# Mixer projections in two 64-row tiles from fp32 weights, key rotation on GpSimd, and another order behind v, in a decoder layer on eight cores

## The chip, the cores and the metric

The kernel runs on the 8 cores of one Trainium2 chip. Each core works on 512 token columns, 80 of its own and 432 of the past that its own depend on, and passes no data to the others; behind the mixer's projections only the 80 own columns are left. The metric is the device time in microseconds of the slowest core.

## The reference, cut to what matters

One step of a decoder layer for a prompt of 512 tokens and 8 sample sequences of 4: a SwiGLU feed-forward (FFN1), a token mixer, a second feed-forward (FFN2), each behind an RMS norm with shift, scale and gate from a conditioning vector, and a final norm. All arrays are fp32. The change touches the mixer and the norm behind it:

```python
u, q, k, v, g = jnp.split(h @ w_in_mix, IN_SPLITS, axis=-1)
y_s5, h_re, h_im = s5_scan(u, ...)
y_s5 = jax.nn.gelu(y_s5)
glu_a, glu_b = jnp.split(y_s5 @ s5_w_glu, 2, axis=-1)
s5_out = glu_a * jax.nn.sigmoid(glu_b)
qh = rotary(q, pos); kh = rotary(k, pos) * (RET_DK ** -0.5)
ret, s_new = retention_chunked(qh, kh, vh, s0)
ret_out = jax.nn.silu(g) * head_norm(ret)
x = x + g2 * (jnp.concatenate([s5_out, ret_out], axis=-1) @ w_out_mix)
h = modulate(rmsnorm(x, norm_ffn2), sh3, sc3)
```

The widths: model 1024, S5 512, four retention heads of 128, mixer output 1024, FFN inner 2816.

## The kernel before, in words

Five engine programs are written out by hand, in a fixed order, with semaphores between them; an engine that waits holds up everything behind it in its own program, and SyncE (`block.sync`, L357) issues every DMA in one order.

Weights come in chunks of 128x2048 fp32 (1 MB) into ten places: three `raw`, four `late`, one `late_eighth`, two `more`. `mid_places` and `late_places` (L283) give each chunk's place, `used(c)` (L301) says what must be done before a place is loaded again, and `load_chunk(c)` (L375) waits for that on SyncE. The chunks of the mixer are u, k, q, v, g (two each, PU to PG), GLU (two), OUT (four); then FFN2 has 22 (UP2) and 11 (DOWN2). Between the first OUT chunk and the other three SyncE waits for `ssm_ready` and stores the S5 state (L422). Before chunk UP2 + 6 it waits for `snew_ready` and stores the retention state.

Most large products use a split: ScalarE writes a rounded high part of a chunk (`split_hi`, `split_out`, `split_late`), VectorE the difference (`split_lo`, and its own `split_out` and `split_late`), and TensorE makes three products, high by high, high by low and low by high (L1528, L1684, L1735). q, g and GLU are made without a split, from fp32 weights, each output tile of 128 rows by 80 own columns at once (`own_projection` L1587, L1648). The output projection is made with a split and with tokens as rows (`out_half`, L1676), so its result is copied (`read_rows`, L732), turned back by TensorE (`turn_rows`, L1691) and then added to x by VectorE (`residual`, L1282). `own_norm` (L1291) makes the norm, with TensorE's mean (`own_mean`, L1699) and ScalarE's square and root (`own_root`, L741).

The order around the change. TensorE: k projection with the past sums (L1511) and S5 inputs (L1498) between; q (L1605); v (L1609), whose last half needs the split of the second v chunk; the y product (L1619); the turned own keys; S from the rotated past keys and v (L1632, waits for `rope_done`); scores; GLU; o (L1657); new state (L1666); g (L1668); the normed o turned (L1672); output projection; the mean; FFN2. VectorE: past products, inputs turned (`turn_inputs`, L1103), split of v's first chunk, scan (L1162), split of v's second chunk, state rotation (L1171 to L1176), state copies for the store (L1178), k rotary, `rotate_k` for four tiles of past keys (L1181), q rotary, decays, y sum, own keys decayed (L1225), statistics of o (L1237) and its norm (L1248), mixer gates, new state, and then FFN2's splits. In FFN2 each hidden tile is made by VectorE (L1330) and turned by TensorE (`turn_hidden`, L1719) behind the second chunk that follows it. GpSimd does nothing between the norm ahead of the mixer and the head norm (L497).

The mixer's small arrays share one stretch of memory: `a_tab` (the scan's factors) lies in `vt`, so v's copies on ScalarE wait for the scan; after the change `kr_tmp` of the rotation lies behind it, also in `vt`.

## Time and profile before

| what | value |
|---|---|
| median of the runs | 683.32 us (lowest 682.82) |
| profiled execution, slowest core (7) | span 678.5 us; its own time is not listed, the median lies 4.8 us above the span |
| spans of the other cores | 674.9 to 678.4 us |
| TensorE busy | 639.8 us (94%) |
| VectorE busy | 540.5 us (80%) |
| ScalarE busy | 256.9 us (38%) |
| GpSimd busy | 197.0 us (29%) |
| DMA | 140.04 MB, mean 206 GB/s |

Times in all views are microseconds from the start of the span. PE is TensorE, PEld its weight loads, DVE VectorE, ACT ScalarE, POOL GpSimd, SP SyncE; an L number is a line of the kernel before. A duration in a timeline covers all instructions of the row, and one TensorE row's count has two entries for each fp32 product. A busy share is a mean over stages with different limits; idle time of an engine costs something only where another waits for it.

### The profile page before, as it was taken

The page shows a single profiled execution, that of the slowest core. Times are in us where ns is not written, and L with a number is a line of the kernel's source. Part 1 is how long each engine was busy: PE and PEld are TensorE (multiplying, and loading weights), DVE is VectorE, ACT ScalarE, POOL GpSimd, SP SyncE. Part 2 cuts the span into 40 slices and gives each one's busy share as a digit, 9 for nine tenths or more (in the row PEclk, how much of TensorE's full clock was granted, in tenths as well). Part 3 has the DMA queues.
Part 4 walks back from the last instruction along what each step waited for, and adds up shares of the span by engine and source line. Part 5 has one row for each costly group of instructions (what it writes and reads, how often), then busy time and mean ns, then how long its engine had stood idle before and what let it go on. Part 6 is the DMA issues. An engine that isn't in the chain of part 4 may idle for free.

```text
span 678.5 us, 8217 instructions; the slowest of 8 cores (674.9 to 678.5 us)
## 1 busy us (share of the span) xinstructions
PE 639.8 (94%) x3092; PEld 485.1 (72%) x3092; DVE 540.5 (80%) x796; ACT 256.9 (38%) x318; POOL 197.0 (29%) x278
## 2 busy tenths in 40 slices
PE   4799999999999899999999899999997897999995
PEld 0138888888887688888888689887885885666663
DVE  0358989999689899999997766567699677999983
ACT  1346234313212213131321445672221525777762
POOL 0000003999999999980000000250000000000000
PEclk9899999999999999999999999999999798999998
DMA  8995575769466665573845123322544839999940
GB/s 251 335 321 196 186 253 182 205 230 263 172 206 207 221 229 219 227 263 125 303 167 188 56 82 105 124 67 97 176 191 144 290 131 315 323 341 342 341 162 20
DMA packets 20631, 140.04 MB, mean 206 GB/s; under 512 B 2544, under 2 KB 2800, under 8 KB 5488
## 3 DMA queue, kind: packets, MB, share of 16 engines
q1 hardware_dynamic: 20592, 139.52, 61.2%
q8 instruction: 24, 0.39, 0.2%
q14 instruction: 15, 0.12, 0.1%
HBM read 138.61 MB, written 0.90 MB: 206 GB/s over the span
## 4 chain that ended last, share of the span: by engine, by line
PE 75%; DVE 12%; DMA 6%; issue 3%; ACT 2%; SPq 1%; DVEq 0%; ACTq 0%
PE acc L1371 26%; PE acc L1376 13%; PE acc L1735 7%; PE acc L1529 5%; DVE pn L787 4%; DMA late<-in_ada_pe 4%; PE acc L1738 3%; DMA raw<-in_down 3%; PE pn L1735 3%; PE acc L1409 2%; PE pn L1529 2%; PE acc L1684 2%; PE acc L1474 2%; DVE wlo L984 1%; PE acc L1391 1%
## 5 line engine op out<-in xcount | busy, mean ns | idle before, releaser
L787 DVE SCALAR_TENSOR_TENSOR pn<-ada,c_row 128x1024 f32<-128x1024 f32 x144 | 182.8, 1269 | 3.8 <-DMA ada<-in_ada 0.6
L1371 PE MATMUL acc<-hl,whi 128*128 128x512 f32 x672 | 164.3, 396 | 0.0
L1371 PEld LDWEIGHTS acc<-hl,whi 128*128 128x128 f32 x672 | 126.6, 188 | 30.9
L507 ACT ACTIVATE whi<-raw 128x2048 fp32r<-128x2048 f32 (+2 forms) x46 | 77.3, 1683 | 56.8 <-DMA raw<-in_down 40.2
L984 DVE TENSOR_TENSOR wlo<-raw,whi 128x2048 fp32r<-128x2048 f32 (+2 forms) x41 | 83.6, 2039 | 13.0 <-ACT whi L507 10.6
L1376 PE MATMUL acc<-hl,wlo 128*128 128x512 f32 x336 | 85.5, 396 | 0.0
L1371 PE MATMUL acc<-hid,whi 128*128 128x512 f32 x308 | 74.6, 397 | 2.1 <-ACT whi L507 2.1
L1376 PEld LDWEIGHTS acc<-hl,wlo 128*128 128x128 f32 x336 | 63.3, 188 | 15.4
L507 ACT ACTIVATE hid<-h 128x512 fp32r<-128x512 f32 x22 | 13.9, 632 | 154.1 <-DVE h L1008 154.1
L1371 PEld LDWEIGHTS acc<-hid,whi 128*128 128x128 f32 x308 | 57.9, 188 | 16.8 <-ACT whi L507 2.9
L488 POOL TENSOR_TENSOR hl<-h,hl 128x256 fp32r<-128x256 f32 (+1 forms) x16 | 12.6, 789 | 136.2 <-ACT hl L507 135.9
L1529 PE MATMUL acc<-whi,hl 128*128 128x512 f32 x128 | 40.6, 398 | 0.6 <-DVE prod L1112 0.6
L1376 PE MATMUL acc<-hid,wlo 128*128 128x512 f32 x154 | 38.7, 398 | 0.0
L1376 PEld LDWEIGHTS acc<-hid,wlo 128*128 128x128 f32 x154 | 28.7, 189 | 6.7
L473 POOL MEMSET epsm<- 128x4 f32 x1 | 0.1, 102 | 112.3 <-ACT s5pow L617 112.3
L524 ACT ACTIVATE tmp<-x 128x504 f32<-128x504 f32 x14 | 8.7, 622 | 52.4 <-DVEq L1032 31.8
L1529 PEld LDWEIGHTS acc<-whi,hl 128*128 128x128 f32 x128 | 23.8, 188 | 6.6 <-DVE prod L1112 1.0
L497 POOL TENSOR_TENSOR hrstd<-mv,epsm 80x4 f32<-80x4 f32 x1 | 0.2, 201 | 93.7 <-DVE mv L1240 93.7
L469 POOL TENSOR_TENSOR et<-u_o,k_o 128x4 f32<-128x4 f32 (+6 forms) x28 | 25.5, 911 | 2.2
L1409 PE MATMUL acc<-ada_pe,prm 128*2 128x512 f32 x32 | 15.3, 639 | 8.9 <-DMA ada_pe<-in_ada_pe 8.9
L1008 DVE TENSOR_TENSOR h<-tmp,acc 128x512 f32<-128x512 f32 x22 | 15.1, 687 | 10.1 <-PE acc L1376 7.3
L467 POOL TENSOR_TENSOR q_o<-et,s5pow 128x4 f32<-128x4 f32 (+6 forms) x28 | 22.5, 805 | 0.0
(365 smaller groups left out, 1084.2 us busy)
## 6 DMA issues: line engine op xcount, KB each, us to landing
ada<-in_ada SPq DMA_DIRECT2D x36, 1024.0 KB, 6.3
raw<-in_up SPq DMA_DIRECT2D x29, 1024.0 KB, 7.6
raw<-in_down SPq DMA_DIRECT2D x16, 704.0 KB, 6.8
raw<-in_proj SPq DMA_DIRECT2D x8, 1024.0 KB, 5.0
late<-in_up SPq DMA_DIRECT2D x8, 1024.0 KB, 11.3
ada_pe<-in_ada_pe SPq DMA_DIRECT2D x4, 1024.0 KB, 11.9
late<-in_ada_pe SPq DMA_DIRECT2D x4, 1024.0 KB, 27.3
more<-in_up SPq DMA_DIRECT2D x4, 1024.0 KB, 9.3
```

The lines of the kernel that those rows point to most:

```text
L467: st.mark(tt(ri, er, qi, ALU.mult))
L469: st.mark(tt(et[:, 0, s, n:2 * n], rr, ii, ALU.subtract))
L507: return fn(out, in_, ACT.Copy, scale=scale)
L787: ins = stt(out=junk, in0=ada[i % 2][:, k], scalar=1.0, in1=c_row[:, c], op0=ALU.mult, op1=ALU.mult, accum_out=mod[:, ADA_DVE[2 * i + k], ...
L984: tt(low(c)[:, at:n], buffer(c)[:, at:n], high(c)[:, at:n].bitcast(F32), ALU.subtract).then_inc(lo_ready, 1)
L1008: tt(h32[i % 2][:], tmp[i % 2][:], bank(n), ALU.mult).then_inc(freed_dve, 1)
L1371: mm(bank(n), w_of(whi[c % HI], t), rhs[:, t, part], start=(t == 0 and part == 0), stop=False)
L1376: ins = mm(bank(n), w_of(low(c), t), rhs[:, t, 0], start=False, stop=(t == tiles - 1))
L1409: ins = mm(acc[i // 2][0:NC_, i % 2], cs[:, k], ada_pe[slot][:, 512 * (k % 4):512 * (k % 4 + 1)], start=(k == 0), stop=(k == DT - 1))
L1529: ins = mm(to, hl[:, k, part, P * t:P * (t + 1)], w, start=(k == 0 and n == 0), stop=(k == DT - 1 and n == 2))
L1735: mm(to[0:OS], x_hl[:, part], whi_late[n % 4][:, at:at + 512], start=first and part == 0, stop=False)
L1738: ins = mm(to[0:OS], x_hl[:, 0], low(c)[:, at:at + 512], start=False, stop=last)
```

## The change

- q, g and GLU: each product of 128 output rows becomes two of 64 (`own_tile`).
- The output projection uses the fp32 weights as they are, in the same tiles, with output rows on the partitions (`out_part`): no split of OUT, no copy of rows, no turning. It is made in four parts: S5 half and retention half, each for two banks.
- The past keys are rotated by GpSimd (`rotate_k`), with six products a tile; v's copies on ScalarE wait for it.
- g is made right behind the y product. VectorE's new order behind the state rotation is: k rotary, y sum, q rotary, decays, state copies for the store. The GLU gate stands ahead of the statistics of o, and behind the split of the first FFN2 chunk on both engines. The new state's sums stand behind the norm and FFN2's fourth split; its store is ahead of chunk UP2 + 10.
- FFN2's first chunks have other places; the first two can be loaded without waiting for the output projection.
- TensorE makes six products that nothing reads ahead of the mean and nine behind it (`stay_busy`).

```diff
-        late_places = (7, 1, 8, 2, 0, 9, 3, 4, 5, 6)
+        late_places = (7, 6, 2, 0, 1, 8, 9, 3, 4, 5)
...
-                if c == UP2 + 6:
+                if c == UP2 + 10:
...
+            def rotate_k(t):
+
+                pool.wait_ge(kt_ready, t + 1)
+                if t == 0:
+                    pool.wait_ge(own_turned, 2)
+                k = kt[:, t].rearrange("p (h w d) -> p h w d", h=HEADS, w=2)
+                cos, sin = (cstv(n)[:, HEADS * HD * t:HEADS * HD * (t + 1)].rearrange("p (h d) -> p h d", h=HEADS)
+                            for n in ("rk_cos", "rk_sin"))
+                st.mark(tt(kr_tmp[:, 0], k[:, :, 0], cos, ALU.mult))
+                st.mark(tt(kr_tmp[:, 1], k[:, :, 1], sin, ALU.mult))
+                st.step(tt(kr_tmp[:, 2], k[:, :, 0], sin, ALU.mult))
+                st.mark(tt(k[:, :, 0], kr_tmp[:, 0], kr_tmp[:, 1], ALU.subtract))
+                st.step(tt(k[:, :, 1], k[:, :, 1], cos, ALU.mult))
+                st.step(tt(k[:, :, 1], k[:, :, 1], kr_tmp[:, 2], ALU.add))
+
+            pool.wait_ge(cst_in, 16)
+            for t in (1, 2, 3, 0):
+                rotate_k(t)
+            pool.sem_inc(rope_done, 1)
...
             act.wait_ge(tok_ready, 4)
             act.wait_ge(scanned, 1)
+            act.wait_ge(rope_done, 1)
             for t in range(4):
                 copy(vt[:, t], tok[t]).then_inc(v_ready, 1)
 
-            def split_out(i):
-
-                act.wait_ge(*arrived(OUT + i))
-                act.wait_ge(*((m_read, CT), (half_done, 3), (tok_ready, 4), (nf_ready, 1))[i])
-                copy(whi_out[i][:], buffer(OUT + i)[:]).then_inc(out_hi, 1)
             act.wait_ge(y_ready, 1)
             fn(y_o[:], y_o[:], ACT.Gelu_apprx_tanh).then_inc(gelu_ready, 1)
-            split_out(0)
-            split_out(1)
-
+            act.wait_ge(own_ready, 2)
+            fn(g_o[:], own4(pn0), ACT.Silu).then_inc(g_ready, 1)
+
+            def split_late(n):
+
+                if n >= CHUNKS - UP2:
+                    return
+                act.wait_ge(*arrived(UP2 + n))
+                if n >= 4:
+                    act.wait_ge(late_done, UP2 + n - 4 + 1 - GLU)
+                else:
+                    act.wait_ge(*((nf_ready, 1), (tok_ready, 4), (tok_ready, 4), (snew_done, 1))[n])
+                copy(whi_late[n % 4][:], buffer(UP2 + n)[:]).then_inc(hi2_ready, 1)
+            split_late(0)
             act.wait_ge(late_done, 1)
             act.wait_ge(s_done, 1)
             fn(sig[:], own4(own_a), ACT.Sigmoid).then_inc(sig_ready, 1)
-            split_out(2)
-            split_out(3)
-            act.wait_ge(own_ready, 2)
-            fn(g_o[:], own4(tok[1]), ACT.Silu).then_inc(g_ready, 1)
-
-            def split_late(n):
-
-                if n >= CHUNKS - UP2:
-                    return
-                act.wait_ge(*arrived(UP2 + n))
-                if n == 3:
-                    act.wait_ge(snew_done, 1)
-                else:
-                    act.wait_ge(late_done, (UP2 + n - 4 if n >= 4 else OUT + n) + 1 - GLU)
-                copy(whi_late[n % 4][:], buffer(UP2 + n)[:]).then_inc(hi2_ready, 1)
-            for n in range(2):
-                split_late(n)
-
-            def read_rows(j, end):
+            split_late(1)
+            split_late(2)
+            fn(rms[:, 0:1], eps_t[:], ACT.Sqrt)
...
-            st.mark(v.tensor_copy(ssm_out[:, :, :, 0:2], z[:, :, :, NS - 1:NS + GB:GB]))
-            v.tensor_copy(ssm_out[:, :, :, 2], z[:, :, :, OS - 1]).then_inc(ssm_ready, 1)
...
             rotary(k_o, swp_k, 1).then_inc(qd_ready, 1)
-            for t in range(4):
-                rotate_k(t)
-            dve.sem_inc(rope_done, 1)
+            st.step(tt(y_o[:], u_o[:], prmv("skip").unsqueeze(2).broadcast_to([P, CT, OS]), ALU.mult))
+            dve.wait_ge(y_done, 1)
+            tt(y_o[:], y_o[:], own4(pn1), ALU.add).then_inc(y_ready, 1)
             rotary(q_o, swp, 2).then_inc(qd_ready, 1)
             dve.wait_ge(qd_ready, 2)
             dec = cstv("qdec").rearrange("p (w h n) -> p w h n", w=2, h=HEADS)
             for w in range(2):
                 tt(q_dec[w][:], q_o[:], dec[:, w], ALU.mult).then_inc(qd_ready, 1)
-
-            dve.wait_ge(y_done, 1)
-            st.step(tt(y_o[:], u_o[:], prmv("skip").unsqueeze(2).broadcast_to([P, CT, OS]), ALU.mult))
-            tt(y_o[:], y_o[:], own4(pn1), ALU.add).then_inc(y_ready, 1)
-
-            def split_out(i):
-                dve.wait_ge(out_hi, i + 1)
-                tt(low(OUT + i)[:], buffer(OUT + i)[:], whi_out[i][:].bitcast(F32), ALU.subtract).then_inc(out_lo, 1)
+            st.mark(v.tensor_copy(ssm_out[:, :, :, 0:2], z[:, :, :, NS - 1:NS + GB:GB]))
+            v.tensor_copy(ssm_out[:, :, :, 2], z[:, :, :, OS - 1]).then_inc(ssm_ready, 1)
 
             dve.wait_ge(kturn, 1)
             for w in range(2):
                 kdec = cstv("kdec")[0:OS, HEADS * w:HEADS * (w + 1)].unsqueeze(2).broadcast_to([OS, HEADS, DK])
                 tt(ko[w][0:OS], tok[0][0:OS].rearrange("p (h d) -> p h d", h=HEADS), kdec, ALU.mult).then_inc(ko_ready, 1)
-            split_out(0)
+
+            def split_late(n):
+
+                if n < CHUNKS - UP2:
+                    dve.wait_ge(hi2_ready, n + 1)
+                    c = UP2 + n
+                    tt(low(c)[:], buffer(c)[:], whi_late[n % 4][:].bitcast(F32), ALU.subtract).then_inc(lo2_ready, 1)
             dve.wait_ge(s_done, 1)
             dve.wait_ge(s0_in, 16)
             tt(s0[:, 0], s0[:, 0], tok[2], ALU.add).then_inc(s_ready, 1)
             dve.wait_ge(sc_done, 1)
             tt(scm[0:OS], tok[1][0:OS, 0:HEADS * OS].rearrange("p (h n) -> p h n", h=HEADS),
                cstv("smask")[0:OS].rearrange("p (h n) -> p h n", h=HEADS), ALU.mult).then_inc(scm_ready, 1)
-            split_out(1)
+            split_late(0)
+
+            dve.wait_ge(sig_ready, 1)
+            dve.wait_ge(late_done, 2)
+            tt(mix[:, 0:CT], sig[:], own4(own_b), ALU.mult).then_inc(mixed, 1)
...
+            tt(mix[:, CT:DT], g_o[:], own4(tok[2]), ALU.mult).then_inc(mixed, 1)
...
+            residual(G2, tok[0:2], ((out_done, 1), (late_done, 4)), summed=False)
+            split_late(1)
+            residual(G2, (own_a, tok[3]), ((out_done, 2), (late_done, 6)))
...
+            own_norm(0, SC3, SH3, nf, 2, split_normed)
+            split_late(2)
+            split_late(3)
             dve.wait_ge(snew_done, 1)
...
+            def own_tile(bank, m, w, at, rhs, first, last):
+
+                for r in (0, P // 2):
+                    ins = mm(bank[r:r + P // 2, OS * m:OS * (m + 1)], w[:, at + r:at + r + P // 2], rhs, start=first, stop=last)
+                return ins
+
...
+                        ins = own_tile(bank, m, buffer(c), 512 * (k % 4) + P * m, nf[:, k], k == 0, k == DT - 1)
...
+            own_projection(PG, pn0)
...
+                        ins = own_tile(to, m, buffer(GLU + i), 512 * k + P * m, y_o[:, k], k == 0, k == 3)
...
-            own_projection(PG, tok[1])
+
+            def out_part(i, b):
+
+                pe.wait_ge(mixed, i + 1)
+                to = ((tok[0], tok[1]), (own_a, tok[3]))[i][b]
+                for m in range(4 * b, 4 * b + 4):
+                    for k in range(4 * i, 4 * i + 4):
+                        c = OUT + k // 2
+                        if m == 0 and k % 2 == 0:
+                            pe.wait_ge(*arrived(c))
+                        ins = own_tile(to, m % 4, buffer(c), D_MODEL * (k % 2) + P * m, mix[:, k], k % 4 == 0, k % 4 == 3)
+                ins.then_inc(out_done if b == 0 else late_done, 1 if b == 0 else 2)
+            out_part(0, 0)
 
             pe.wait_ge(on_ready, 1)
             for h in range(HEADS):
                 ins = nc.tensor.transpose(tok[2][:, OS * h:OS * (h + 1)], on[0:OS, h], ident[0:OS, 0:OS])
             ins.then_inc(onturn, 1)
-            pe.wait_ge(g_ready, 1)
-
-            def out_half(i, b):
-
-                pe.wait_ge(*((glu_ready, i + 1) if i < CT // 2 else (r_ready, 1)))
-                pe.wait_ge(out_hi, i + 1)
-                pe.wait_ge(out_lo, i + 1)
-                for s in range(2):
-                    at = D_MODEL * s + 512 * b
-                    for n, (part, w) in enumerate(((0, whi_out[i]), (1, whi_out[i]), (0, low(OUT + i)))):
-                        ins = mm(tok[b][0:OS], mix_hl[:, 2 * i + s, part], w[:, at:at + 512],
-                                 start=(i == 0 and s == 0 and n == 0), stop=(i == 3 and s == 1 and n == 2))
-                if b == 0 and i == 3:
-                    ins.then_inc(rows_done, 1)
-                if b == 1:
-                    ins.then_inc(late_done, 1)
-
-            def turn_rows(n, b):
-
-                pe.wait_ge(rows_ready, 2 * n + b + 1)
+            out_part(0, 1)
+            out_part(1, 0)
+            out_part(1, 1)
...
+            def stay_busy(n):
+
+                for _ in range(n):
+                    mm(tok[2][:, 0:P], ident, ident, start=True, stop=True)
+
+            stay_busy(6)
             own_mean(0)
+            stay_busy(9)
...
+                if i == 2:
+                    pe.wait_ge(snew_ready, 1)
```

## Rows read from the trace of the kernel before

**Rows 1.** TensorE's timeline behind v: start, duration (us), operation, count, [idle before <-releaser]
```profile
507.34 0.63 PE L1529 MATMUL acc<-whi,hl 128*128 128x512 f32 x2
...
519.28 1.39 PE L1619 MATMUL pn<-z,lc 128*32 128x80 f32 x64
...
527.88 6.72 PE L1632 MATMUL acc<-vt,kt 128*128 128x128 f32 x32 [5.74 <-DVEq L1207]
...
546.58 7.27 PE L1595 MATMUL acc<-nf,raw 128*128 128x80 f32 x64
...
554.37 0.69 PE L1684 MATMUL acc<-whi_c,mix_hl 128*80 128x512 f32 x2 [0.25 <-ACT g_o L717]
...
566.69 0.50 PE L1695 MATMUL acc<-prm,res_rows 80*128 80x80 f32 x4 [0.68 <-ACT res_rows L507]
...
572.65 3.67 PE L1735 MATMUL acc<-whi_c,nf_hl 128*80 128x512 f32 x8 [2.67 <-DVE nf_hl L1316]
```

**Rows 2.** Windows: busy us of each engine (instructions), TensorE's granted clock, DMA share, GB/s
```profile
526.00:528.00 2.00, 0.12 (x1) 0.12 (x1) 1.82 (x6) 0.00 (x0) 0.00 (x0) 0.50 1.03 313
...
534.00:536.00 2.00, 2.00 (x23) 2.00 (x22) 2.00 (x2) 1.98 (x2) 0.00 (x0) 1.00 1.01 406
```

**Rows 3.** VectorE's timeline around v and behind it, columns as in rows 1
```profile
491.58 2.29 DVE L984 TENSOR_TENSOR more_lo<-more,whi 128x2048 fp32r<-128x2048 f32 x1 [2.98 <-ACT whi L507]
493.80 0.48 DVE L1109 TENSOR_TENSOR prod<-acc,et 128x320 f32<-128x320 f32 x1
...
505.21 2.29 DVE L984 TENSOR_TENSOR more_lo<-more,whi 128x2048 fp32r<-128x2048 f32 x1
...
517.35 0.18 DVE L1179 COPY ssm_out<-z 128x32 f32<-128x32 f32 x1
...
527.92 0.49 DVE L1200 TENSOR_TENSOR q_o<-q_o,cst 128x320 f32<-128x320 f32 x1
...
531.10 1.28 DVE L1225 TENSOR_TENSOR ko<-acc,cst 80x512 f32<-80x512 f32 x2
...
544.99 0.89 DVE L1237 BATCH_NORM_STATS2 stat<-acc 80x6 f32<-80x128 f32 x4 [5.99 <-PE acc L1658]
...
547.72 1.36 DVE L1248 TENSOR_SCALAR on<-acc,mv,hrstd 80x128 f32<-80x128 f32 x4 [1.43 <-POOL hrstd L498]
```

**Rows 4.** The chain of waits in FFN2: start, duration (us), what
```profile
586.67 1.84 PE pn L1735 x8
```

**Rows 5.** TensorE's timeline, first past sums and the product behind them
```profile
459.31 1.15 PE L1511 MATMUL acc<-ut,lam_t 128*64 128x64 f32 x32
460.39 0.73 PE L1529 MATMUL pn<-whi,hl 128*128 128x512 f32 x2
```

**Rows 6.** ScalarE's timeline, one split
```profile
557.48 1.92 ACT L507 ACTIVATE whi_c<-late_eighth 128x2048 fp32r<-128x2048 f32 x1 [3.16 <-PE acc L1684]
```

**Rows 7.** GpSimd's timeline, two products ahead of v
```profile
434.73 1.62 POOL L488 TENSOR_TENSOR hl<-h,hl 128x256 fp32r<-128x256 f32 x2 [0.73 <-ACT hl L507]
```

**Rows 8.** Line L837 in 424 to 428 and 433 to 437: ns min/median/max
```profile
L837 DVE TENSOR_TENSOR h<-h,tmp x2: 424/425/426, 425.1 to 425.6; 128x256 f32<-128x256 f32 x2
...
L837 DVE TENSOR_TENSOR h<-h,tmp x2: 419/642/865, 434.4 to 434.9; 128x256 f32<-128x256 f32 x2
```

**Rows 9.** Lines by form, 106 to 303 (GpSimd busy) and 304 to 380 (idle)
```profile
L1008 DVE TENSOR_TENSOR h<-tmp,acc 128x512 f32<-128x512 f32 x12 | 8.2, 687 | 6.0 <-PE acc L1376 5.6
...
L1008 DVE TENSOR_TENSOR h<-tmp,acc 128x512 f32<-128x512 f32 x6 | 4.1, 687 | 2.4 <-issue 2.2
```

**Rows 10.** SyncE's timeline, output chunks and the first FFN2 chunk
```profile
520.31 2.51 SPq L389 DMA_DIRECT2D late<-in_out  x3
522.87 0.77 SPq L389 DMA_DIRECT2D late_eighth<-in_up  x1
```

**Rows 11.** DMA issues in 519 to 545: count, size, us to landing
```profile
late_eighth<-in_up SPq DMA_DIRECT2D x1, 1024.0 KB, 16.1
```

**Rows 12.** VectorE's timeline, the first hidden product of FFN2
```profile
582.93 0.41 DVE L1330 TENSOR_TENSOR res_rows<-res_rows,acc 80x256 f32<-80x256 f32 x1
```

More of the change, by code:

```diff
@@ L382, in load_chunk @@
                     sp.wait_ge(m_done, CT)
-                elif place(c) == 6:
-                    sp.wait_ge(late_done, UP2 - GLU)
                 elif place(c) >= RAW:
@@ new lines, in residual @@
+            def residual(g, banks, done, summed=True):
+                for b in range(2):
+                    dve.wait_ge(*done[b])
+                    t = slice(4 * b, 4 * b + 4)
+                    for c, cols in parts:
+                        st.mark(tt(gs[:, t, cols], own4(banks[b])[:, :, cols], mod[:, g + 4 * b:g + 4 * b + 4, c:c + 1].broadcast_to([P, 4, cols.stop - cols.start]), ALU.mult))
+                    st.wait()
+                    ins = tt(xo[:, t], xo[:, t], gs[:, t], ALU.add)
+                    if summed:
+                        ins.then_inc(xo_sum_ready, 1)
+                    else:
+                        st.mark(ins)
```

136 lines of the change are left out of this document (41 added, 95 removed).

## The prediction

> **What bounds the kernel now.** I read the timeline of TensorE first. Up to the y product at 519.28, behind the v projection, it works without a gap that matters. Then [rows 1]: it idles 5.74 us for VectorE until 527.88, S runs 6.72 us, GLU, o and the new state follow to 546.58, g takes 7.27, the output projection starts at 554.37, the turned residual at 566.69, and FFN2 at 572.65 after 2.67 us of waiting for the norm. The view by windows tells why S is long: the granted clock was 0.50 (1.2 GHz) in the window behind the idle time, and 1.00 (2.4 GHz) at 534 [rows 2]. The timeline of VectorE tells what was waited for: the last state copy ends at 517.53, and the rotations fill the time up to the q rotary at 527.92 [rows 3]. In FFN2 TensorE goes from chunk to chunk; the fifth starts at 586.67 in the chain of waits [rows 4]. So the change is worth what it brings FFN2's start forward from 572.65, plus what it does to the first FFN2 chunks.
>
> **The change part by part.**
>
> *Tiles of 64 rows.* g has 32 fp32 products, 128 wide with 80 columns. The past sums have the nearest narrow form, 64-row tiles with 64 columns: 16 products from 459.31 to 460.39, so 0.135 us for a pair; their duration of 1.15 exceeds their spacing by 0.07 [rows 5]. With this taken off, a product of g costs (7.27 - 0.07) / 32 = 0.225, and the y product, in 32-row tiles with 80 columns, 1.32 / 8 = 0.165 for a set of four [rows 1]. A pair at 80 columns lies between 0.135 and 0.225 (no gain); I take 0.165, the row with the same columns. A projection of 32 pairs is then 5.3 us for 7.2. The output projection is 64 pairs, 10.6 us in four parts of 2.65, for 11.6 now (554.37 to 566.0, where the wait ahead of the turning begins). It drops four splits of 1.92 us on ScalarE [rows 6] and four of 2.29 on VectorE [rows 3].
>
> The Trainium skill, TensorEngine Tiling (Array Packing), section Overview, promises up to 2x for an output dimension of at most 64. By it a pair would be 0.112, an estimate, and the 48 pairs on the end path would bring 2.5 us more. Rows 5 bear out a gain, but a smaller one.
>
> *GpSimd rotates the keys.* VectorE loses 24 products: of the 10.4 us from 517.53 to 527.92 all but the k rotary's three of 0.49 [rows 3], 9.0 us. GpSimd gets 24 products of 128x256, some 0.72 to 0.8 each (two in 1.62 with a short wait) [rows 7]: 18 us alone, from 488.7, when the keys are copied. Only v's copies at 519 need it, so its own time is hidden. But it runs beside VectorE. A VectorE product of 128x256 with both inputs in SBUF takes 425 ns alone and 865 beside such a GpSimd product [rows 8], 0.44 us more. With one input in PSUM nothing is lost: FFN1's product of 128x512 takes 687 ns with and without GpSimd [rows 9]. From 491.58 to 517.2 VectorE has 21 instructions of the first kind: two splits, four sums of the turned inputs, the entry, two scans, twelve products of the state rotation. Of the 24 GpSimd products some four fit into the 2.98 us for which VectorE waits ahead of 491.58 and five beside the two groups of four PSUM products from 493.80 [rows 3]; 15 are left: 15 x 0.44 = 6.6 us. The bounds are 0 and 24 x 0.72 = 17.3. Eight of the 15 lie ahead of the end of v's second split (505.21 + 2.2). That split has no slack: the second half of v starts at 507.34 [rows 1]. So v ends 3.5 us later, at 522.8, the state rotation at 523.8 and the y product at 524.4.
>
> *New order behind v.* VectorE goes on with the k rotary (1.4), the y sums, the q rotary and the decays (together 3.2, as from 527.92 to 531.10) and only then the state copies (0.3): 528.7, where it was 517.53 [rows 3]. SyncE waits for these copies between the first output chunk and the other three, and every FFN2 chunk queues behind. They were issued from 520.31 on, now from 529.3. The first FFN2 chunk was issued at 522.87 [rows 10] and landed after 16.1 us, at 539.0 [rows 11], the last of five chunks, 18.7 us behind 520.31. One of the five is now issued earlier; with a fifth of some 17 us of transfer less it lands 15.3 us behind 529.3, at 544.6.
>
> That chunk is new on the path: its split stands ahead of sigmoid on ScalarE and ahead of the GLU gate on VectorE, and the statistics of o stand behind the gate. High part 1.92 (546.5), low part 2.25 (548.8), gate 0.45 (549.2), statistics to the normed o 4.1 (544.99 to 549.08) [rows 3]: 553.3. TensorE alone would be sooner. Between S's end and g lie 12.0 us now (534.6 to 546.58), of which GLU has 7.2 and the new state 1.7 (from 544.9); so y 524.4, g 5.3, k turned 0.5, S at full clock 16 x 0.225 = 3.6, GLU 5.3, the rest 4.8: 543.9, with o ready at 542.2. It idles five us for the gate. If its clock falls as in rows 2, the first output part runs at S's pace of 6.72 / 16 = 0.42 for 128 columns, so 0.26 a pair, 4.2 us, beside the statistics, and some 0.5 us of half clock are left behind them. Then the transposes 0.45, three parts of 2.65 and that 0.5: 562.2.
>
> *Behind the output projection.* The residual reads the banks directly. From the end of the last transpose, 567.1, to FFN2 are 5.5 us [rows 1]; the same steps follow 562.2: FFN2 at 567.7, 4.9 us earlier. The six unread products (1.4 us) lie under the residual and its square, the nine (2.0) under root, reciprocal and the first normed tiles, within the 2.67 us of waiting; without that cover they cost their length. They keep the clock up: the first chunk's eight products took 3.67 us, the fifth's 1.84. Four chunks and a turn took 14.0 us; with 2 x 2.8 for the third and fourth, the first two took 8.3, and at full clock, held up by the norm's tiles, some 6.0. But the new-state sums (2.7, four of 128x512) now stand behind the fourth split on VectorE. The first hidden product began at 582.93 [rows 12], 10.3 us behind FFN2's start, and now comes at 13.0. TensorE turns it behind the fourth chunk, 11.7 us after the start, waits until 13.5, and starts the fifth chunk at 13.7 for 14.0: 0.3 gained. The store of the state now holds the eleventh chunk back until 10.9 us behind the start; I set up to 0.5 at the end for that, against the 0.3.
>
> **The sum.** 678.5 - 4.9 + 0.1 = 673.7 for the span. Between span and median (683.32) lie 4.8 us, so 678.5.
>
> **Rivals.**
>
> *No collision.* If GpSimd disturbs nothing, v ends at 519.2, y at 520.6, the state copies at 523.8, and all behind moves along by 4.9: 673.6. For it: rows 9; against it: rows 8. The Trainium skill, Advanced Engine Details and Errata, section VectorE Performance Modes, says that GpSimd and VectorE's two-port modes block each other, and its table gives fp32 products no such mode. By that rule this case would hold; rows 8 disagree.
>
> *The chunk does not decide.* If it lands by 538, the statistics follow o: 542.2 + 4.2, transposes, 7.9: 554.8, FFN2 at 560.3, 671.1; with no collision as well some 667. For it: fewer chunks in flight can land sooner. Against it: SyncE's order, and four chunks that need their transfers.
>
> *The rotation blocks VectorE throughout (slower).* If each of the 24 stands in the way for its whole 0.72, the state copies come 10.7 us later still: 689.2. It ends above the kernel before from 4.8 us beyond the forecast's 6.6, that is 11.4 of delay, 0.48 a product if all collide. Against it: rows 9 and the wait at 491.58.
>
> *The tiles do not work side by side.* At 0.225 a pair the three parts cost 2.9 more, 681.4; if each tile cost a whole product, 13.7 more, 692.2. Rows 5 speak against both.
>
> **How the numbers follow.** Forecast 0.48 (675 to 683), no collision 0.20 (670 to 676), chunk not deciding 0.17 (664 to 672), blocked throughout 0.09 (684 to 700), tiles 0.06 (681 to 697). A measurement of this kernel tells about 2% from no change: 669.7 and 697.0. Below lie most of the third case and some of the second, 0.20; above 0.05; between 0.75. The range 667 to 687 leaves out a part of the third and most of the slower cases.
>
> **What would show it.** Pairs at 0.165; GpSimd busy from 489 to 520, the state rotation ending near 524, v near 523; the state copies near 529 and the output chunks issued behind them; ScalarE waiting for the first FFN2 chunk until about 545 and TensorE idle ahead of the output projection; FFN2 from 568 at full clock, with one wait of 2 us at the first turned hidden tile. It is wrong if FFN2 starts before 562 or after 574, or if VectorE's products from 491 to 517 keep their length.

## The result and the profile after

The changed kernel takes 686.47 us (median of 6 runs, 685.24 to 687.86), the kernel before 682.82 beside it; the ratio on record is 1.0061, 95% interval 1.004 to 1.0083. The forecast was 678.5, so the sign was missed: 3.7 us more instead of 4.8 less, at the upper end of the range. The profiled execution took 686.09, with a span of 684.1. All times here leave out slow executions, in which a die runs at a lower granted clock and takes 4% or more longer (738.87 us in one of the kernel before).

The metric is the slowest core, and the cores' spans are read first:

```profile
core 0: 675.8 us, clock 0.978
core 1: 679.1 us, clock 0.976
core 2: 682.0 us, clock 0.976
core 3: 671.8 us, clock 0.978
core 4: 674.0 us, clock 0.978
core 5: 684.1 us, clock 0.971
core 6: 680.0 us, clock 0.978
core 7: 673.2 us, clock 0.983
```

Before, they lay between 674.9 and 678.5. Now cores 0, 3, 4 and 7 end at 671.8 to 675.8, around the 673.7 of my sum, and their neighbours 1, 2, 5 and 6 at 679.1 to 684.1: in each pair (0 and 1, 2 and 3, 4 and 5, 6 and 7) one core trails. Over the timed runs the mean of the eight spans rose from 676.6 to 678.0, the difference within a pair from 2.9 to 7.5, and the slowest core's distance from the mean from 3.3 to 3.8 (three sets of runs) to 6.5.

TensorE's timeline on core 5 (columns as in [rows 1]):

```profile
528.15 0.80 PE L1604 MATMUL pn<-z,lc 128*32 128x80 f32 x32 [1.26 <-DVEq L1187]
528.88 4.65 PE L1570 MATMUL pn<-nf,raw 128*64 128x80 f32 x128
...
533.93 3.74 PE L1619 MATMUL acc<-vt,kt 128*128 128x128 f32 x32
...
555.97 0.80 PE L1570 MATMUL acc<-mix,more 128*64 128x80 f32 x8 [8.57 <-DVE mix L1229]
...
567.13 1.88 PE L1570 MATMUL acc<-mix,late 128*64 128x80 f32 x48 [1.54 <-issue]
...
574.96 2.36 PE L1719 MATMUL acc<-whi_c,nf_hl 128*80 128x512 f32 x8 [0.62 <-DVE nf_hl L1289]
...
588.59 0.36 PE L1708 MATMUL acc<-prm,res_rows 80*128 80x80 f32 x2 [2.02 <-DVE res_rows L1310]
588.74 2.58 PE L1719 MATMUL pn<-whi_c,nf_hl 128*80 128x512 f32 x8
591.12 1.91 PE L1722 MATMUL pn<-wlo,nf_hl 128*80 128x512 f32 x4
```

Against [rows 1]: g takes 4.65 us for 7.27, so (4.65 - 0.07) / 32 = 0.143 a pair, worked as the prediction worked its 0.225; S takes 3.74 for 6.72. The idle time ahead of S is gone; in its place stand 8.57 us ahead of the output projection, which VectorE's GLU gate (`mix`) ends, and 2.02 at the first turned hidden tile. The gate came late because the first FFN2 chunk did. SyncE, ScalarE and VectorE on core 5:

```profile
533.04 0.35 SPq L422 DMA_DIRECT2D out_ssm<-ssm_out  x1
533.51 1.30 SPq L388 DMA_DIRECT2D late<-in_out  x3
534.86 1.59 SPq L388 DMA_DIRECT2D late_eighth<-in_up  x1
```

```profile
551.28 1.91 ACT L526 ACTIVATE whi_c<-late_eighth 128x2048 fp32r<-128x2048 f32 x1 [17.27 <-DMA late_eighth<-in_up]
```

```profile
499.49 0.93 DVE L1125 TENSOR_TENSOR z<-prod 128x320 f32<-128x320 f32 x1
...
505.52 6.41 DVE L1172 TENSOR_TENSOR_SCAN z<-a_tab,zero,z 128x1280 f32<-128x1280 f32 x2
...
514.54 1.35 DVE L1181 TENSOR_TENSOR rot<-z,et 128x640 f32<-128x640 f32 x1
...
527.21 0.82 DVE L1186 TENSOR_TENSOR z<-z,rot 128x640 f32<-128x640 f32 x1
...
532.71 0.21 DVE L1205 COPY ssm_out<-z 128x64 f32<-128x64 f32 x1
...
553.23 2.29 DVE L1218 TENSOR_TENSOR late_eighth_lo<-late_eighth,whi_c 128x2048 fp32r<-128x2048 f32 x1 [14.44 <-ACT whi_c L526]
```

The stages, each from one mark in TensorE's timelines to the next, as means over the eight cores of one profiled execution of each kernel; the forecast's column is worked from its own steps on core 7:

| stage | before | forecast | after | change |
|---|---|---|---|---|
| to q's start (code not changed) | 488.4 | 0 | 489.1 | +0.8 |
| q's start to the y product | 30.5 | +3.5 | 33.4 | +2.9 |
| y product to S | 8.6 | -1.2 | 7.8 | -0.9 |
| S to the output projection | 25.7 | -7.5 | 20.7 | -5.0 |
| output projection to FFN2 | 18.3 | +0.2 | 18.8 | +0.6 |
| FFN2 to the last turned residual | 96.4 | +0.1 | 97.6 | +1.2 |
| from there to the end | 9.0 | 0 | 10.2 | +1.1 |
| sum (of unrounded steps) | 676.8 | -4.8 | 677.5 | +0.7 |

In the forecast's column the y product starts where v ends, at 522.8. From S to the output projection the leading cores (0, 3, 4, 7) take 18.1 to 20.5 us, the trailing ones 22.0 to 22.8. From q's start to FFN2 the forecast had 567.7 - 488.8 = 78.9; the leading cores take 78.9 in the mean, the trailing ones 82.5. Core 5, which sets this execution's time, also began q at 492.79, 4.0 behind core 7 of before; the last core's start of q lies anywhere from 488.8 to 492.2 in the twelve experiments, whose code is the same up to there, so I don't put this down to the change. Its 7.6 us above the forecast are then 4.0 at q's start, 3.3 from there to FFN2 and 3.2 behind that, less 2.8 that the forecast had added too much between span and time.

Why a core trails is seen in the windows of TensorE's clock and DMA (columns as in [rows 2]), core 4 first, then its neighbour 5:

```profile
530.00:535.00 5.00, 5.00 (x106) 4.92 (x107) 1.08 (x2) 0.00 (x0) 0.00 (x0) 1.00 0.99 403
535.00:540.00 5.00, 4.94 (x77) 4.68 (x74) 0.00 (x0) 0.00 (x0) 0.00 (x0) 1.00 1.02 401
540.00:545.00 5.00, 1.64 (x15) 1.45 (x13) 0.97 (x1) 2.89 (x2) 0.00 (x0) 1.00 1.01 295
```

```profile
530.00:535.00 5.00, 5.00 (x117) 4.91 (x113) 3.78 (x11) 2.19 (x3) 0.00 (x0) 1.00 0.11 36
535.00:540.00 5.00, 5.00 (x84) 4.92 (x85) 1.50 (x3) 0.00 (x0) 0.00 (x0) 1.00 0.83 269
540.00:545.00 5.00, 5.00 (x102) 4.91 (x99) 0.00 (x0) 0.00 (x0) 0.00 (x0) 1.00 1.00 311
...
550.00:555.00 5.00, 0.00 (x0) 0.00 (x0) 1.77 (x1) 3.69 (x4) 0.00 (x0) 0.50 0.99 321
```

Core 4 issues its chunks from 527.4, moves 403 GB/s while core 5 is still held, and has its first FFN2 chunk 14.7 us behind the first of these issues. Core 5 follows at 533.5 with some 270 to 310 GB/s beside a busy neighbour and needs 17.8. Behind it the clock is at 0.50 (1.2 GHz) after 8.57 us without a product. The Trainium skill, HBM Reference, section Specifications (TRN2), says that the two cores of a domain share its bandwidth, about 358 GB/s each when both stream and about 425 for one alone. The trace has the shape, with lower numbers (403, and 269 to 321). The other traces agree: in the 13 in which this chunk is the last of these issues, the core of a pair that issues later waits longer in 51 of 52 pairs; other ways of pairing the eight cores give 30 to 49 of 52. What the two share isn't shown by a run.

### The profile page after: what moved, and what is told of

It is laid out like the page before. It is cut to its first block, busy times and chain, and to the rows that moved or that the text cites. A ratio compares the mean times of both kernels' runs of the same rounds, so it can differ in the third digit from the quotient of the medians.

```text
span 684.1 us, 9042 instructions; the slowest of 8 cores (671.8 to 684.1 us)
## 1 busy us (share of the span) xinstructions
PE 637.2 (93%) x3514; PEld 483.5 (71%) x3514; DVE 530.5 (78%) x767; ACT 249.4 (36%) x312; POOL 227.6 (33%) x302
## 4 chain that ended last, share of the span: by engine, by line
PE 70%; DVE 14%; DMA 9%; issue 3%; ACT 2%; SPq 1%; DVEq 0%; ACTq 0%
PE acc L1351 26%; PE acc L1356 13%; PE acc L1719 5%; PE acc L1509 5%; DVE pn L797 4%; DMA late<-in_ada_pe 3%; PE pn L1719 3%; DMA raw<-in_down 3%; PE acc L1722 3%; PE acc L1389 2%; DMA late_eighth<-in_up 2%; PE pn L1509 2%; PE acc L1570 2%; PE acc L1454 2%; DVE wlo L994 1%
## 5 line engine op out<-in xcount | busy, mean ns | idle before, releaser
L1351 PE MATMUL acc<-hid,whi 128*128 128x512 f32 x308 | 76.2, 403 | 2.1 <-ACT whi L526 2.1
L526 ACT ACTIVATE hid<-h 128x512 fp32r<-128x512 f32 x22 | 13.9, 633 | 149.4 <-DVE h L1018 149.4
L1356 PE MATMUL acc<-hid,wlo 128*128 128x512 f32 x154 | 40.2, 411 | 0.0
L1509 PEld LDWEIGHTS acc<-whi,hl 128*128 128x128 f32 x128 | 23.7, 188 | 12.1 <-issue 4.3
L543 ACT ACTIVATE tmp<-x 128x504 f32<-128x504 f32 x14 | 8.7, 622 | 54.6 <-DVEq L1042 33.4
L468 POOL TENSOR_TENSOR et<-u_o,k_o 128x4 f32<-128x4 f32 (+6 forms) x28 | 24.1, 861 | 2.2
L466 POOL TENSOR_TENSOR q_o<-et,s5pow 128x4 f32<-128x4 f32 (+6 forms) x28 | 24.2, 866 | 0.0
L1389 PE MATMUL acc<-ada_pe,prm 128*2 128x512 f32 x32 | 16.2, 670 | 8.6 <-DMA ada_pe<-in_ada_pe 8.6
L469 POOL TENSOR_TENSOR et<-q_o,swp 128x4 f32<-128x4 f32 (+6 forms) x28 | 22.5, 802 | 0.0
```

The costliest lines, as they stand in the source:

```text
L466: st.mark(tt(ri, er, qi, ALU.mult))
L468: st.mark(tt(et[:, 0, s, n:2 * n], rr, ii, ALU.subtract))
L469: st.step(tt(et[:, 1, s, n:2 * n], ri, ir, ALU.add))
L526: return fn(out, in_, ACT.Copy, scale=scale)
L1351: mm(bank(n), w_of(whi[c % HI], t), rhs[:, t, part], start=(t == 0 and part == 0), stop=False)
L1356: ins = mm(bank(n), w_of(low(c), t), rhs[:, t, 0], start=False, stop=(t == tiles - 1))
```

## The experiments

Each is an edit of the changed kernel or of an experiment before it. Times in one table, details below; ratios are to the kernel before in the same set of runs, with 95% intervals.

| edit | us | ratio | interval | within a pair |
|---|---|---|---|---|
| changed kernel | 686.47 | 1.0061 | 1.004 to 1.0083 | 7.5 |
| e1: S5 state stored later | 679.97 | 0.9953 | 0.9937 to 0.9969 | 5.3 |
| e2: no rotation at all | 679.41 | 0.9944 | 0.9926 to 0.9963 | 7.0 |
| e3: new-state sums early | 680.56 | 0.9971 | 0.9955 to 0.9988 | 5.7 |
| e4: e1 + gate first | 675.63 | 0.9888 | 0.9866 to 0.9909 | 3.6 |
| e5: e4 + sums in two waits | 672.10 | 0.985 | 0.9821 to 0.9879 | 2.8 |
| e6: e5 + unread products ahead of v | 669.75 | 0.9817 | 0.9802 to 0.9832 | 3.3 |
| e7: q 128 rows wide | 682.62 | 1.0002 | 0.9986 to 1.0019 | 5.2 |
| e8: e5 + rotation on VectorE | 673.75 | 0.9874 | 0.9843 to 0.9905 | 3.9 |
| e9: e8 + unread products | 669.02 | 0.9812 | 0.9771 to 0.9852 | 3.0 |
| e10: e6 without those at the norm | 670.25 | 0.9835 | 0.9802 to 0.9868 | 2.6 |
| e11: e6, output 128 rows wide | 673.03 | 0.9884 | 0.9844 to 0.9925 | 3.7 |
| e12: first FFN2 chunk issued first | 678.53 | 0.9938 | 0.991 to 0.9967 | 4.5 |

### The late chunk: e1, e4, e12

e1 moves the wait for the S5 state behind five loads:

```diff
-            sp.wait_ge(ssm_ready, 1)
-            sp.dma_start(a["ssm"], ...).then_inc(stored, 16)
             for c in range(OUT + 1, CHUNKS):
+                if c == UP2 + 2:
+                    sp.wait_ge(ssm_ready, 1)
+                    sp.dma_start(a["ssm"], ...).then_inc(stored, 16)
```

> Changed kernel, but SyncE stores the S5 state ahead of chunk UP2 + 2 and no longer between the first output chunk and the other three, so that five chunks don't wait for the state copies. Theory (the hold on SyncE sets when the first FFN2 chunk lands): the three output chunks are issued behind v, at 526.3 on a core with the profiled core's times and not at 533.5; with the same 17.8 us from there to the landing, the chunk is there at 544.1 and not at 551.3, VectorE's GLU gate comes 7.2 us earlier, TensorE idles 1 to 2 us and not 8.6 ahead of the output projection, and the time falls from 686.5 by 6 to 9 us, to 677 to 681. Rival one (the two cores of a pair share what brings the chunks, and the chunk lands when that has room): the issue moves up by 7 us, the landing by less than 2, the time stays above 684. Rival two (VectorE's and ScalarE's chain behind o decides): the chunk lands earlier, but the normed o moves by less than 3 us, 683 to 685.

e4 also moves that chunk's split: behind sigmoid on ScalarE, and on VectorE behind the normed o:

```diff
-            split_late(0)
             dve.wait_ge(sig_ready, 1)
...
             ins.then_inc(on_ready, 1)
+            split_late(0)
             dve.wait_ge(onturn, 1)
```

> As the kernel with the later store of the S5 state, and in addition the split of the first FFN2 chunk stands behind sigmoid on ScalarE and behind the normed o on VectorE, so that neither the GLU gate nor the statistics wait for that chunk. Theory (the chunk was on the path only by this order): the gate follows GLU by 0.9 us, near 543.7 on a core with the profiled core's times, the statistics follow o (545.4), the normed o is done at 549.6 and not at 559.9, the output projection runs at full clock from its start, FFN2 starts 10 to 11 us earlier than in the changed kernel; the time 674 to 677. Rival one (transfers decide, chunk for chunk): FFN2 waits for its first chunks instead, and the gain over the later store alone is below 1 us. Rival two (the instruction order costs elsewhere: the split now stands ahead of the retention half's gate on VectorE): the gain over the later store alone is 1 to 2 us, 677 to 679.

e12 leaves all orders as in the changed kernel but one:

```diff
+            load_chunk(UP2)
             sp.wait_ge(ssm_ready, 1)
...
-            for c in range(OUT + 1, CHUNKS):
+            for c in (c for c in range(OUT + 1, CHUNKS) if c != UP2):
```

> Changed kernel, but SyncE issues the first FFN2 chunk right behind the first output chunk, ahead of the store of the S5 state and of the other three output chunks. All other orders stay. Theory (the chunk is late because it is the fifth behind the hold): it is issued some 1.5 us behind the start of the y product and not 8.7, lands within 8 us of that, the GLU gate follows GLU, 10 us behind S and not 20; the other three output chunks land about 15 us behind S, where the output projection starts; FFN2 5 to 7 us earlier, 679 to 681. Rival one (what was late is now an output chunk): TensorE waits for them in the output projection, and the time stays above 683. Rival two (the trailing core of a pair gets its chunks late in any order): the landing moves by less than 3 us on these cores, 683 to 686.

SyncE and ScalarE of e1, on its slowest core:

```profile
524.10 2.78 SPq L388 DMA_DIRECT2D late<-in_out  x3
526.93 0.44 SPq L388 DMA_DIRECT2D late_eighth<-in_up  x1
```

```profile
544.75 1.91 ACT L527 ACTIVATE whi_c<-late_eighth 128x2048 fp32r<-128x2048 f32 x1 [13.28 <-DMA late_eighth<-in_up]
```

The issues are 6.8 us earlier against the y product (means over the cores), the landing only 3.2, as it now takes 20.0 us and not 16.4: the loads meet those of the neighbour. So rival one, the shared source, was right for half of the way. The time fell by 6.5 all the same, inside the range given: the mean of the spans by 4.4, the rest by cores that differ less. TensorE still waits for the gate, 2.1 us in the mean (6.8 in the changed kernel). In e4 the chunk lands as late (12.1 us behind S, 12.8 in e1), but nothing waits for it. VectorE of e4:

```profile
540.70 0.49 DVE L1229 TENSOR_TENSOR mix<-sig,acc 128x320 f32<-128x320 f32 x1 [4.86 <-PE acc L1571]
...
547.43 2.28 DVE L1219 TENSOR_TENSOR late_eighth_lo<-late_eighth,whi_c 128x2048 fp32r<-128x2048 f32 x1
```

The gate waits for TensorE's GLU, 10.1 us behind S and no longer 20.2, and the pair's difference is back at 3.6. e12 reaches the same from the other end: ScalarE has the chunk at 534.31 on the slowest core, and it lands 2.0 us behind S in the mean, the gate comes 9.8 behind S, FFN2 32.8 (39.5 in the changed kernel, 32.6 in e4), and that order alone is worth 7.9 us:

```profile
534.31 1.91 ACT L527 ACTIVATE whi_c<-late_eighth 128x2048 fp32r<-128x2048 f32 x1 [2.13 <-DMA late_eighth<-in_up]
```

So the chunk was on the path by its place in two queues, SyncE's and ScalarE's; either move takes it off.

### The collision: e2, e7, e8

e2 drops the 24 GpSimd products, so its keys stay unrotated and its outputs are not those of the reference:

```diff
-            pool.wait_ge(cst_in, 16)
-            for t in (1, 2, 3, 0):
-                rotate_k(t)
+            pool.wait_ge(kt_ready, 4)
+            pool.wait_ge(own_turned, 2)
             pool.sem_inc(rope_done, 1)
```

> Changed kernel without the rotation of the past keys on any engine: GpSimd only passes on the word that the keys are copied, so S is made from unrotated keys. All else stays. Theory (VectorE's products beside GpSimd's cost 0.4 to 0.6 us more each, and v waits for VectorE): VectorE's products of 128x256 between the keys' copy and the state rotation take 0.43 to 0.50 us again, the state rotation ends 6 to 7 us earlier against the start of the q projection, so do the state copies and the landing of the first FFN2 chunk, and the time falls by 5 to 7 us to 679.5 to 681.5. Rival one (v is bound by TensorE, its waits for VectorE only moved): the state rotation ends within 2 us of where it did, 684.5 to 686.5. Rival two (the chunk lands when the transfers have room): the state copies come 6 us earlier, the landing less than 2, 684 to 686.

VectorE of e2, core 5, the same three kinds of rows as above:

```profile
492.44 0.49 DVE L1124 TENSOR_TENSOR z<-prod 128x320 f32<-128x320 f32 x1
...
496.33 5.66 DVE L1171 TENSOR_TENSOR_SCAN z<-a_tab,zero,z 128x1280 f32<-128x1280 f32 x2
...
504.35 0.82 DVE L1180 TENSOR_TENSOR rot<-z,et 128x640 f32<-128x640 f32 x1
```

0.93 goes back to 0.49, 6.41 to 5.66, 1.35 to 0.82. On core 5 the state rotation ends 28.2 us behind q's start, 35.2 in the changed kernel: the collisions cost 7.0. The other side pays too; GpSimd's timeline in the changed kernel, one product alone and one beside the scan:

```profile
494.17 0.73 POOL L505 TENSOR_TENSOR kr_tmp<-kt,cst 128x256 f32<-128x256 f32 x1
...
505.99 3.26 POOL L505 TENSOR_TENSOR kr_tmp<-kt,cst 128x256 f32<-128x256 f32 x1
```

The Trainium skill, SBUF — State Buffer, section SBUF: two separate sides, tells of a port pair that a VectorE operation with two SBUF inputs and a GpSimd operation that reads SBUF hold one at a time; this trace agrees, and it decides against the rule by which my first rival would have held. The 7.0 did not all come back: y moved by only 0.3 to 0.7 us on five cores and by 2.2 to 2.9 on three, because on those five the clock falls in v (last section). The time fell by 7.1, the mean of the spans by 5.1.

e7 makes q in 128-row products again:

```diff
+                        if wide:
+                            at = 512 * (k % 4) + P * m
+                            ins = mm(bank[:, OS * m:OS * (m + 1)], buffer(c)[:, at:at + P], nf[:, k], start=k == 0, stop=k == DT - 1)
...
-            own_projection(PQ, own_b)
+            own_projection(PQ, own_b, wide=True)
```

> Changed kernel with the q projection in products of 128 rows again, as before; g, GLU and the output projection keep the tiles of 64 rows. Theory (q's 2.6 us are lost in v's wait for VectorE): q takes 7.3 and not 4.65 us, v's first two waits shrink from 2.2 and 1.9 us to about 0 and 1.4, no core works at half clock in v, the y product starts where it did or up to 2 us earlier on cores that had the half clock: 684 to 686.5. Rival (q is on the path): every core is 2 to 2.7 us later behind v, 688.5 to 689.

The y product stands 33.3 us behind q's start, 33.4 with the tiles: q's 2.6 us gain nothing. That holds. The time, however, fell by 3.8 and not by 0 to 2.5. From S to FFN2 the profile has 37.6 us for 39.5: 0.8 lie ahead of the output projection, with the chunk landing 0.8 earlier behind S, for a reason that is open; 1.2 lie in the projection, where no core makes the stop that all eight make in the changed kernel (next section).

e8 puts the rotation back on VectorE, in e5 (`rotate_k` as in the kernel before; GpSimd's and ScalarE's wait for it are gone):

```diff
             tt(y_o[:], y_o[:], own4(pn1), ALU.add).then_inc(y_ready, 1)
+            for t in range(4):
+                rotate_k(t)
+            dve.sem_inc(rope_done, 1)
             rotary(q_o, swp, 2).then_inc(qd_ready, 1)
```

> As the kernel with the three orders, but VectorE rotates the past keys, by the code and with the scratch place of the kernel before, behind the y sum and ahead of the q rotary; v's copies no longer wait for GpSimd. Theory (GpSimd's rotation costs VectorE 5 to 7 us ahead of the state rotation and saves it 9 behind): the state rotation ends 5 to 7 us earlier against the start of q, S starts within 2 us of where it did, behind some 5 us of idle time and at half clock at first, which costs 2 to 3 us: 1 to 4 us above the three orders. Rival one (what the products lose beside GpSimd is all on the path, and S is not): 2 to 5 us below the three orders. Rival two: no difference beyond 0.7 us.

y comes 1.7 us earlier, S 3.3 later behind it; FFN2 75.2 us behind q's start, 74.1 in e5. The times differ by 1.65 us, with overlapping intervals: with the chunk off the path, where the keys are rotated matters little.

### The new state's sums: e3, e5

e3 moves the block of the four sums, unchanged, from behind `split_late(3)` on VectorE to ahead of its `split_late(0)`; e5 (built on e4) makes one half in VectorE's wait for GpSimd's `hrstd`, one in its wait for FFN2's root:

```diff
+            dve.wait_ge(snew_done, 1)
+            new_state(0)
             dve.wait_ge(hrstd_ready, 1)
...
+                if j == 0:
+                    new_state(1)
+                    st.wait()
+                    dve.sem_inc(snew_ready, 1)
                 dve.wait_ge(root2_ready, j + 1)
```

> Changed kernel with the four sums of the new state on VectorE ahead of the low part of the first FFN2 chunk, where VectorE idles 14.4 us in the profile, and no longer behind FFN2's fourth split. Theory (these 2.7 us make TensorE wait 2.0 us at the first turned hidden tile, and the half clock behind this wait costs another 1.6 on some cores): no wait there, the chunks behind it at 2.05 us, SyncE's store of the new state no longer holds chunk UP2 + 10; from FFN2's start to the last turned residual 94.8 us and not 96.8 to 98.3, the time down by 2 to 3.6 us, to 683 to 684.5. Rival (the chunks behind the tenth, or the hidden tiles themselves, are the limit): the wait goes to another chunk, and the stretch keeps its 96.8, 686.

> As the kernel with the later store and the gate first (675.6), and in addition the new state's sums are made in two halves in two waits of VectorE: the first where it waits for GpSimd's root of the variances, the second where it waits for the root of FFN2's norm. Theory (the sums made TensorE wait 2.0 us at the first turned hidden tile, and on some cores work at half clock behind it): no wait there, FFN2's start to the last turned residual 94.5 us on all cores and not 96.8 to 98.3, FFN2's start unmoved within 0.5; 672 to 673.5. Rival one (with FFN2 this early its chunks come too late): TensorE waits for chunks instead and the time stays above 674.5. Rival two (the halves push the norm back by their 1.4 us each): FFN2 starts 1.5 to 2.8 later, 674 to 676.

The fifth chunk in e3 (TensorE), to be held against 588.59 to 591.12 above:

```profile
584.66 2.05 PE L1719 MATMUL pn<-whi_c,nf_hl 128*80 128x512 f32 x8
586.54 1.07 PE L1722 MATMUL pn<-wlo,nf_hl 128*80 128x512 f32 x4
```

No wait, and FFN2 to the last turned residual takes 94.5 us on every core of both experiments. In the changed kernel it is 96.8 on four cores and 98.3 on the other four, where the products behind the wait run long (2.58 and 1.91). e3's time fell by 5.9, more than the 2 to 3.6 expected; 3.1 are this stretch, 1.7 the slowest core's smaller distance from the mean (4.8 for 6.5), the rest is not placed. e5 came out as expected: 672.1.

### Unread products and tiles: e6, e9, e10, e11

e6 puts 7 and 6 unread products into TensorE's two waits at v's start:

```diff
+            def v_clear(t):
+                for _ in range({2: 7, 0: 6}.get(t, 0)):
+                    mm(pn0[:, 0:P], ident, ident, start=True, stop=True)
+                pe.wait_ge(bu_read, CT - 1 if t >= 2 else CT)
+            projection(PV, tok, v_clear, during_v)
```

> As the kernel with the three orders, and in addition TensorE makes 7 and 6 unread products of 128x128 in the two waits for VectorE ahead of v and between its first tiles. Theory (the shorter q only reached v's wait for VectorE's reads sooner: 2.16 and 1.9 us of waiting in the changed kernel, behind which some cores make v's first products at half clock, 1.05 us a pair and not 0.63): no core works at half clock in v, v ends 2 to 3 us earlier on those cores, and the slowest core, if it is one of them, gains that: 1 to 3 us below the three orders. Rival one (VectorE's second split or the state rotation holds the y product anyway): v's products are shorter, the y product starts within 0.5 us of where it did, no change. Rival two (slower: the unread products last longer than the waits and v starts later): 0.5 to 1 us above the three orders.

e9 does the same with 7 and 2 in e8, and 18 ahead of S:

```diff
+            for _ in range(18):
+                mm(tok[2][:, 0:P], ident, ident, start=True, stop=True)
             pe.wait_ge(rope_done, 1)
```

> Kernel with the three orders and the rotation of the past keys on VectorE, and in addition unread products on TensorE in its waits: 7 and 2 ahead of v and between its first tiles, 18 ahead of S. Theory (with GpSimd silent the y product comes 30.4 us behind q's start on a core without half clock in v and 32.9 on one with it; S waits 4.5 us for the rotation and then takes 6.2 us at half clock, 3.7 at full): all cores at 30.4 to 30.7, S at 3.7, so S to FFN2 30 us and not 32.4; q to FFN2 71.5 us, against 72.8 in the kernel with the three orders and unread products ahead of v (669.8); 667.5 to 669. Rival one (chunks or VectorE decide behind S): S is shorter, FFN2 starts where it did, 671 to 673. Rival two (the unread products ahead of S last longer than the wait): S later by up to 1 us, 669.5 to 670.5.

e10 takes e6 and removes `stay_busy(6)` and `stay_busy(9)`; e11 takes e6 and makes the output projection 128 rows wide:

```diff
-                        ins = own_tile(to, m % 4, buffer(c), D_MODEL * (k % 2) + P * m, mix[:, k], k % 4 == 0, k % 4 == 3)
+                        at = D_MODEL * (k % 2) + P * m
+                        ins = mm(to[:, OS * (m % 4):OS * (m % 4 + 1)], buffer(c)[:, at:at + P], mix[:, k], start=k % 4 == 0, stop=k % 4 == 3)
```

> Kernel with the three orders and unread products ahead of v (669.8), but without the six and nine unread products around the mean. Theory (they keep the clock up): TensorE's first FFN2 chunk starts at the same time, its first eight products take about 3.7 us and not 2.4, the next four 1.9 and not 1.1, FFN2's start to the last turned residual 95.7 to 96.3 us and not 94.5: 671 to 671.7. Rival one (the norm's tiles hold up the first chunk anyway): no difference beyond 0.5. Rival two (the unread products delay the mean): 0.5 to 1 us faster without them.

> Kernel with the three orders and unread products ahead of v (669.8), but the output projection in products of 128 rows; q, g and GLU keep the tiles of 64. Theory (a pair takes 0.139 us, a product of 128 rows 0.225): 64 products, the first of them under the statistics, so 48 on the path: 48 x 0.086 = 4.1 us more, less up to 1 us for the gap without a releaser in the last part, which has half as many instructions then: FFN2 3 to 4 us later, 672.8 to 674. Rival one (the gap in the last part and VectorE's residual set the end of the projection, not its products): below 1.5 us more. Rival two (the gap goes away altogether and was over 2 us): 1 to 2 us more.

In e6 the clock stays up in v, but y stands 33.3 us behind q's start as without: rival one, the state rotation holds it. Of the 2.35 us below e5, 1.3 lie between S and FFN2 (31.7 for 33.0), and the intervals overlap; inconclusive. In e9 the same filling brings y to 30.4 on all cores (30.4 to 33.0 in e8), as expected, and S to FFN2 30.8 for 32.4; the time equals e6's. e10 is 0.5 us above e6 with overlapping intervals, so the times decide nothing (671 to 671.7 was expected). Its first FFN2 products:

```profile
563.19 3.43 PE L1727 MATMUL acc<-whi_c,nf_hl 128*80 128x512 f32 x8 [3.07 <-DVE nf_hl L1301]
```

They take 3.43 for 2.36, and FFN2 to the last turned residual 96.1 for 94.5, as expected: the stage shows what the unread products are worth. e11 is 3.3 above e6, S to FFN2 34.6 for 31.7: the output tiles are worth 2.9 us. e4 to e6 and e8 to e11 all beat both kernels with intervals well below 1; e6 and e9 are the fastest, 1.8% and 1.9% below the kernel before. Against the 2% that the prediction allows for a measurement none of these ratios is a clear change; the narrower intervals tell them apart.

## Why the prediction was wrong

**Right in mechanism and size.** A pair takes 0.143 us (0.165 taken). The collisions cost 7.0 (6.6). The three output chunks are issued 40.7 us behind q's start (40.5: 529.3 against 488.78). TensorE waits for the gate and then works at half clock, S runs at full, and the wait of 2 us at the first hidden tile is there, with the fifth chunk 13.8 us behind FFN2's start (13.7). On the four leading cores the sum comes out from q to S (41.1 us, forecast 41.4), to the output projection (19.1, 19.0) and to FFN2 (18.7, 18.5).

**The step that failed: "it lands 15.3 us behind 529.3".** This took one core's traffic of before and left out a fifth of it. Measured: 13.9 to 16.2 us on the leading cores, 17.8 to 18.5 on the trailing ones. The metric takes the trailing ones, so their 2.5 to 3.2 us count in full, and "idles five us" became 8.57. A step further back is the same fault: while nothing waited for a chunk's landing, a core that trailed in transfers lost nothing by it: before, the later core of a pair took at most 0.3 us longer from S to the output projection. The new order turned the pair's lag into time. e4 and e12 show this by taking the wait away in two ways: the difference within a pair falls from 7.5 to 3.6 and 4.5, and it stays at 2.6 to 3.9 in the other six that have e4's order. e1, with a part of the wait, has 5.3. But e3 and e7 keep the wait and have 5.7 and 5.2, so some 2 of the 7.5 have another cause, which is open.

**Mis-sized: "starts the fifth chunk at 13.7 for 14.0: 0.3 gained".** The wait was foreseen, the clock behind it priced at nothing: 1.5 us on half of the cores, core 5 among them, and the stretch without the wait shows what it cost in all, 94.5 for 96.8 to 98.3 (e3, e5).

**Costed at nothing: a stop among the tiles.** "Three parts of 2.65" is more than met by the products, but all eight cores stop for 0.2 to 1.9 us at the same instruction of the last part (core 5: 1.54), released by nothing that the profile shows. Counted from q's start, 839 entries of TensorE lie ahead of it, and this count decides, not the place. e6 has 26 entries more ahead of v; there the stop comes 26 entries earlier in the projection, with 74 and not 48 behind it:

```profile
553.50 2.79 PE L1575 MATMUL acc<-mix,late 128*64 128x80 f32 x74 [1.91 <-issue]
```

e9, with 54 more, has it 54 earlier; in e7, with 64 fewer, no core stops in the projection, whose code is the same, and in e11 the projection ends before the count. Other such stops come at 585, 712 and 967 entries, so 127 or 128 apart or a multiple of that; the one at 585 lies in the GLU product. On core 5 the DMA view of 564 to 566.5, around the start of the stop, lists one packet of the kind `instruction`. That TensorE waits for its instructions is the likely reading; no run changes their loading alone.

**Rightly counted at nothing: q.** The sum lets v follow VectorE's second split, so q's shorter products bring nothing; e7 shows that its tiles bring y no earlier at all.

**The base.** 4.8 us were added between span and median. The kernel before takes in the mean only 1.9 to 2.4 more than its slowest span, whose mean is 680.0 to 680.4: core 7's 678.5 was a short execution. The 1.1 us (1.8 on core 5) behind the last turned residual were not foreseen: on core 5, 0.9 is the last mean at half clock (2.00 for 1.12); on all cores the last store of the output takes 2.8 to 2.9 us from issue to landing and not 1.8, and why is open.

**The rivals.** "No collision" fell with e2, "blocked throughout" with 7.0 against 17, "tiles not side by side" with 0.143. "The chunk does not decide" is what e4 made true: 675.6. No slower rival named the trailing core. The time was in the given range, 667 to 687, by luck: FFN2 starts at 574.96 on core 5, later than the 574 that the prediction set as its own limit, in part because its q begins late.

## What to carry to other kernels

Before a load is put where a chain must wait for it, look at all cores' landing times and not at the profiled one's: here the core of a pair that asked later waited longer, and the slowest core is the metric. A split of weights that are needed later should not stand ahead of a gate that is needed now, in any engine's queue, and a store that waits for a copy should not stand ahead of loads that wait for nothing. A wait of 2.0 us on TensorE cost 2.3 to 3.8 here, since the products behind it ran at half clock on four of eight cores. Halving products doubles the instructions, and stops came at fixed counts of these.

## What the hardware showed that was not expected

The same wait does not always lower the clock. At v's start TensorE idles 2.16 and then 1.2 to 1.9 us on every core of the changed kernel. Core 5, with 2.16 and 1.90, keeps a granted clock of 1.00 throughout; on core 3, with 2.16 and 1.91, it falls to 0.50, and its timeline shows pairs of products of 1.05 us, 0.63 at full clock:

```profile
494.08 0.70 PE L1509 MATMUL acc<-whi,hl 128*128 128x512 f32 x2 [2.16 <-DVE prod L1122]
...
497.62 1.22 PE L1509 MATMUL acc<-whi,hl 128*128 128x512 f32 x2 [1.91 <-DVE prod L1122]
...
499.06 1.05 PE L1509 MATMUL acc<-whi,hl 128*128 128x512 f32 x2
```

This is also where e2's gain stopped: without the collisions v is what y waits for, and 5 of 8 cores lose some 2.5 us to that clock (y 32.9 us behind q's start for 30.4 on core 5, which keeps it).
